# One order of two split steps and one softmax step in a two-block transformer kernel

## The chip, the cores and the metric

The kernel runs on one core of a Trainium2 chip. The figure of merit is the device time of one execution in microseconds, as the median of several runs. Beside it stands one execution that the hardware profiler recorded. All views and rows in this document come from such a recorded execution.

## The reference, cut to what matters

The kernel computes two transformer blocks on 256 positions of width 2048, with batch 1 and in float32. Nearly all of its work is products of the activations with weight matrices, each of which is read once.

```python
def first_block(...):    # in words: attention in three kinds of heads, w_out, then
    ...
def conv_ffn(h, w_up, conv_w, conv_b, w_down):
    u = h @ w_up                               # 2048 -> 2 x 5632
    up = jnp.pad(u, ((0, 0), (CONV_WIDTH - 1, 0), (0, 0)))
    acc = conv_b
    for j in range(CONV_WIDTH):                # 3 taps
        acc = acc + conv_w[j] * up[:, CONV_WIDTH - 1 - j:CONV_WIDTH - 1 - j + S]
    a, g = jnp.split(acc, 2, axis=-1)
    return (jax.nn.silu(g) * a) @ w_down
def second_block(...):
    y_attn = mla_branch(...)                   # 16 heads, softmax over 256 keys
    y_rnn = rglru_branch(...)                  # 16 blocks of 128 channels
    ...
def rglru_branch(...):
    xc = lax.conv_general_dilated(x_r, ...)    # 4 taps
    r, i = sigmoid(xb @ w_rg_a + b_rg_a), sigmoid(xb @ w_rg_x + b_rg_x)
    a = jnp.exp(log_a)                         # log_a from r and lru_lambda
    b = jnp.sqrt(-jnp.expm1(2.0 * log_a)) * (i * xc)
    _, h = lax.associative_scan(combine, (a, b), axis=1)
    y = h * jax.nn.gelu(y_r)
    return y @ w_rnn_o
```

After these come two gated projections, `w_out_2`, a layer of 16384 experts (all scores `x @ peer_u.T`, the best 16 of each of 8 heads, gates, then the gated sum over `peer_v`), and a last gated projection. A softmax is computed as exp(s - max), a sum, a division and the product with the values.

## The kernel before, in words

**Pieces.** The weights come in 1292 pieces that are split. A whole one has 128 partitions by 1024 float32 (512 KB); some are narrower, with 768 or 512 columns. A few further pieces (a bias table, the first compression weights) are used as loaded. SyncE loads each piece in order into one of 5 raw buffers (L1141). TensorE multiplies in a float32r form, so each piece is split in two: ScalarE copies it, rounded, into `sph`, the upper half (L1471), and VectorE subtracts that from the raw piece and writes `spl`, the lower half (L1749). There are 4 buffers for a pair of halves. A whole piece is then used by 24 matmuls of 256 columns (L1192: upper by upper, upper by lower, lower by upper for 8 blocks of 128 rows), or by 12 of 512 columns (L1376) for the expert values. L1201 is the same product with the operands exchanged.

**One program, five queues.** The program is written once as a list of steps, and each engine then goes through the list and issues its own part of every step, in that order. An engine never takes a later instruction ahead of one that waits. So the place of a step in the list decides only what it stands behind on its own engine. For a piece the list has `take`, `lin` (the matmuls), `give`, then the evacuation of the tile where it is complete (`evac`, mostly VectorE out of PSUM), and one piece later what was deferred with `later` (`taps`, the convolution on VectorE; `glu`).

**Where the split stands.** `place_loads` (L1056) goes through the list once and puts in the `load` and `split` steps. At `give` of piece n it first calls `pump` and only then marks the buffers of piece n free. The split that is put there is therefore that of piece n+3, into the buffer of piece n-1; both halves of it, ScalarE's and VectorE's, stand at this one place, ahead of the evacuation of piece n. The raw buffer counts as free from there on, and its next `load` waits for the lower half.

**Softmax.** `weave` (L458) runs attention jobs in rounds, with weight pieces as fillers between them. A round n has `back` of job n-lag-1 (product with the values, L1329), `trans` of job n-lag (transposes on TensorE, L1311, and a copy), `front` of job n, and then its share of fillers. In `front`, TensorE makes the scores (L1301), VectorE adds the bias and takes the maximum (L1901) and negates it (L1906), ScalarE does the exponential (L1531), and VectorE waits for it, takes the reciprocal (L1908) and multiplies (L1921, L1924). There are four such weaves: 48 and 8 and 16 jobs in the first block, with a lag of 3, 1 and 3, and 32 jobs in the second block, with a lag of 2. A job of the second weave has three parts.

**Stages.** After the attention of the first block (to about 640 us of the span) comes the feed-forward layer (640 to 1430): chunks of eight pairs of `up` tiles (two pieces each, `evac`, `taps`, `glu`, `halves`), and `down` tiles in between. Then come the projections of the second block (1458 to 1640), its attention and recurrence together (to 1945), the gated projections (to about 2403), the expert scores with the selection of the best (to 3243), the expert values (to about 3970) and the last projection. `recurrent(j)` takes two pieces for the convolved input (`xr`: L1671, L1444, `taps` L1760), two for the gate (`yr`: L1671 to L1679 on VectorE, with ScalarE between), and then has the step `rec`: two gate products on TensorE (L1338, L1339), and on VectorE L1977 to L1994, seven instructions and a clear between waits for ScalarE (L1562 to L1574). `project(p)` has six pieces: two of 768 columns for q (evacuated in L1686), one of 768 columns for the rotated part of q (`rope`: four copies on ScalarE, L1437, then L1718 to L1725 on VectorE), two of 512 for k, and one whole one for v (L1201). Three PSUM banks go round for these products.

## Time and profile before

| | |
|---|---|
| median of 3 runs | 4124.8 us (4123.44 to 4126.61) |
| the profiled execution's own time | 4115.08 us |
| its span, first to last instruction | 4113.2 us |
| mean granted clock of TensorE | 0.974 of full |
| PE, PEld, DVE, ACT, POOL busy | 96%, 89%, 62%, 46%, 15% |
| DVE line L1749, lower halves | 1292 instructions, 1543.8 us busy, 1000.3 us idle ahead of them |
| ACT line L1471, upper halves | 1292 instructions, 1315.2 us busy |

The page counts an engine as busy by the instructions it recorded. Matmuls overlap, and their ends are modelled, so a busy share of 100% for PE means that no gap was seen. Idle time "before" an instruction is put down to what ended it. The span runs from 0 to 4113.2 us, and every stretch below is given in it.

### The profile page before, as it was taken

The page shows a single profiled execution, that of the slowest core. Times are in us where ns is not written, and L with a number is a line of the kernel's source. Part 1 is how long each engine was busy: PE and PEld are TensorE (multiplying, and loading weights), DVE is VectorE, ACT ScalarE, POOL GpSimd, SP SyncE. Part 2 cuts the span into 40 slices and gives each one's busy share as a digit, 9 for nine tenths or more (in the row PEclk, how much of TensorE's full clock was granted, in tenths as well). Part 3 has the DMA queues.
Part 4 walks back from the last instruction along what each step waited for, and adds up shares of the span by engine and source line. Part 5 has one row for each costly group of instructions (what it writes and reads, how often), then busy time and mean ns, then how long its engine had stood idle before and what let it go on. Part 6 is the DMA issues. An engine that isn't in the chain of part 4 may idle for free.

```text
span 4113.2 us, 67140 instructions
## 1 busy us (share of the span) xinstructions
PE 3928.4 (96%) x28266; PEld 3664.7 (89%) x28266; DVE 2532.6 (62%) x4344; ACT 1877.4 (46%) x2731; POOL 610.1 (15%) x474
## 2 busy tenths in 40 slices
PE   7999999999999988988999999999999999999998
PEld 7886889999999988887999999999999888888878
DVE  4454466666666677777555567777545455555565
ACT  3333345444444545555444444555444344444454
POOL 1000001000000120000000028888700000000011
PEclk9898999999999999999999999999999999999999
DMA  4432346666665554343656668888876677777744
GB/s 161 157 122 73 104 125 200 203 206 202 203 203 167 157 162 136 127 131 117 190 184 186 186 185 190 206 203 205 217 224 207 195 236 237 230 239 230 237 149 139
DMA packets 266414, 743.47 MB, mean 181 GB/s; under 512 B 60478, under 2 KB 87518, under 8 KB 265983
## 3 DMA queue, kind: packets, MB, share of 16 engines
q1 hardware_dynamic: 215422, 688.69, 54.0%
q0 software_dynamic: 50688, 50.49, 6.0%
q8 instruction: 221, 3.62, 0.4%
q14 instruction: 83, 0.67, 0.0%
HBM read 703.23 MB, written 35.83 MB: 180 GB/s over the span
## 4 chain that ended last, share of the span: by engine, by line
PE 76%; DVE 14%; ACT 6%; issue 2%; POOL 1%; DMA 0%; SPq 0%; DVEq 0%; ACTq 0%; POOLq 0%
PE ps L1192 51%; PE ps L1376 17%; DVE spl L1749 6%; ACT sph L1471 4%; PE ps L1201 2%; DVE t L1760 2%; PE ps L1301 1%; PE ps L1329 1%; DVE t L1671 1%; DVE t L1982 1%; PE ps L1311 1%; PE ps L1253 1%; POOL total L2102 1%; DVE t L1942 0%; ACT t L1550 0%
## 5 line engine op out<-in xcount | busy, mean ns | idle before, releaser
L1192 PE MATMUL ps<-hcat,sph 128*128 128x256 f32 x11840 | 2175.8, 286 | 64.7 <-DVE spl L1749 37.1
L1749 DVE TENSOR_TENSOR spl<-raw,sph 128x1024 fp32r<-128x1024 f32 (+2 forms) x1292 | 1543.8, 1197 | 1000.3 <-ACT sph L1471 999.0
L1192 PEld LDWEIGHTS ps<-hcat,sph 128*128 128x128 f32 x11840 | 1863.6, 194 | 90.4 <-DVE spl L1749 45.3
L1192 PE MATMUL ps<-hcat,spl 128*128 128x256 f32 x5920 | 1684.3, 285 | 0.0
L1471 ACT ACTIVATE sph<-raw 128x1024 fp32r<-128x1024 f32 (+2 forms) x1292 | 1315.2, 1025 | 797.5 <-PE ps L1192 530.2
L1192 PEld LDWEIGHTS ps<-hcat,spl 128*128 128x128 f32 x5920 | 1146.1, 194 | 0.0
L1192 PE MATMUL ps<-t,sph 128*128 128x256 f32 x3488 | 633.7, 284 | 32.2 <-DVE spl L1749 15.1
L1376 PE MATMUL ps<-sph,t 128*128 128x512 f32 x2048 | 646.2, 397 | 9.1 <-DVE t L2067 9.1
L1192 PEld LDWEIGHTS ps<-t,sph 128*128 128x128 f32 x3488 | 542.1, 191 | 40.0 <-DVE spl L1749 19.9
L1192 PE MATMUL ps<-t,spl 128*128 128x256 f32 x1744 | 493.2, 283 | 0.0
L1376 PEld LDWEIGHTS ps<-sph,t 128*128 128x128 f32 x2048 | 386.1, 189 | 102.8 <-DVE t L2067 9.3
L2125 POOL DMA_INDIRECT gates_scratch<-t x256 | 439.4, 1716 | 124.2 <-issue 76.4
L1376 PE MATMUL ps<-spl,t 128*128 128x512 f32 x1024 | 406.1, 397 | 0.0
L2102 POOL TENSOR_TENSOR total<-total,sqs 128x256 f32<-128x256 f32 x98 | 88.3, 901 | 1961.7 <-ACT sqs L1496 1957.8
L1192 PEld LDWEIGHTS ps<-t,spl 128*128 128x128 f32 x1744 | 332.7, 191 | 0.0
L1376 PEld LDWEIGHTS ps<-spl,t 128*128 128x128 f32 x1024 | 193.1, 189 | 46.7
L1459 ACT ACTIVATE t<-t 128x256 f32<-128x256 f32 x128 | 53.4, 417 | 261.8 <-DVE t L1693 261.8
L2135 POOL DMA_DIRECT2D t<-park_scratch x32 | 24.1, 752 | 876.3 <-DVE t L2064 871.6
L1586 ACT ACTIVATE t<-t 128x256 fp32r<-128x256 f32 x128 | 53.6, 419 | 206.6 <-DVE t L2064 206.6
L1531 ACT ACTIVATE t<-t 128x128 f32<-128x128 f32 (+1 forms) x120 | 54.4, 453 | 202.5 <-DVE t L1906 173.9
L1423 ACT ACTIVATE t<-t,vec 128x256 f32<-128x256 f32 x88 | 52.9, 602 | 192.3 <-DVE t L1671 192.3
L1760 DVE SCALAR_TENSOR_TENSOR t<-t,vec 128x255 f32<-128x255 f32 (+2 forms) x224 | 107.6, 481 | 8.3 <-ACT t L1423 4.0
(245 smaller groups left out, 2361.0 us busy)
## 6 DMA issues: line engine op xcount, KB each, us to landing
raw<-in_u_dense SPq DMA_DIRECT2D x256, 512.0 KB, 4.5
raw<-in_peer_v SPq DMA_DIRECT2D x256, 512.0 KB, 4.6
raw<-in_w_up SPq DMA_DIRECT2D x176, 512.0 KB, 4.3
raw<-in_w_down SPq DMA_DIRECT2D x80, 512.0 KB, 4.3
raw<-in_w_in SPq DMA_DIRECT2D x52, 512.0 KB, 4.1
gates_scratch<-t POOLq DMA_DIRECT2D x32, 512.0 KB, 2.9
raw<-in_w_xr SPq DMA_DIRECT2D x32, 512.0 KB, 4.1
raw<-in_w_yr SPq DMA_DIRECT2D x32, 512.0 KB, 3.9
```

The source lines that it names most:

```text
L1192: ins = e.matmul(o, lhsT=a[c][:, j * 128:(j + 1) * 128], rhs=L["x"][d][:, n, :], start=k0 + j + c + d == 0, stop=k0 + j == last and c == 1)
L1201: ins = e.matmul(o, lhsT=L["x"][c][:, n, i * 128:(i + 1) * 128], rhs=a[d][:, j * w:(j + 1) * w], start=n + c + d == 0, stop=n == last and ...
L1376: ins = e.matmul(bank[4 * i + 2 * half + cb].ap, lhsT=c[x][:, i * 128:(i + 1) * 128], rhs=v[y][:, 512 * cb:512 * cb + 512], start=n + x + ...
L1423: e.activation(L["buf"], L["u"], ACT.Identity, bias=vcol("conv_b", n), scale=vcol("conv_w", n)).then_inc(*A.up(("cv", L["id"])))
L1459: e.activation(L["dst"], L["dst"], ACT.Gelu_apprx_tanh).then_inc(*A.up(ev))
L1471: e.activation(spl_ap[p["spl"]][0][:, 0:p["n"]], raw_ap[p["raw"]][:, 0:p["n"]], ACT.Copy).then_inc(*A.up(("hi", s[1])))
L1531: e.activation(b, b, ACT.Exp, bias=c[:, 3:4], scale=scale, accum_out=c[:, 4 + n:5 + n]).then_inc(*A.up(("e", job["id"], n)))
L1586: e.activation(o[0], t, ACT.Copy).then_inc(*A.up(("ch", n)))
L1749: e.tensor_tensor(l[:, 0:p["n"]], raw_ap[p["raw"]][:, 0:p["n"]], h[:, 0:p["n"]].bitcast(fp32), ALU.subtract).then_inc(*V.up(("lo", s[1])))
L1760: e.scalar_tensor_tensor(out=b[:, j:S], in0=L["u"][:, 0:S - j], scalar=w, in1=b[:, j:S], op0=ALU.mult, op1=ALU.add).then_inc(*V.up(("ev", ...
L2102: e.tensor_tensor(into, into, b, ALU.add).then_inc(*G.up(("sqp", N["id"], n, c)))
L2125: e.indirect_dma_start(out=D["gates_flat"], out_offset=bass.IndirectOffsetOnAxis(ap=epos[:, i, c:c + 1], axis=0), in_=gat[:, i, c:c + 1], ...
```

## The change

The step `split` becomes two. `hi` (ScalarE's upper half) is put where the split is pumped. `lo` (VectorE's lower half) is held back in a list of one: `lows(1, ...)`, called at each `take`, lets all but the newest go, and those that the taken piece needs. The raw buffer counts as free where `lo` stands. At `give` of piece n the buffers are now marked free before `pump`, so `hi` of piece n+4 stands there, and waits for the last matmul of piece n. `lo` of piece n+3 stands at `take` of piece n+1, behind the evacuation of piece n. In `weave`, the last part of `front` becomes a step of its own, `shares` (the reciprocal and the product), put behind the `front` of the next job, and the second weave gets a lag of 2. A branch for pieces with `cut` 2, on GpSimd, goes; no piece has it.

```diff
--- before.py
+++ after.py
@@ -458,7 +458,7 @@
     def weave(jobs, front, back, fillers, lag=2):
         todo = [list(f) + [0, None][len(f) - 2:] for f in fillers]
         rounds = len(jobs) + lag + 1
-        now = [None]
+        now, behind = [None], []
 
         def advance(n, most, due):
             while most > 0 and (todo or now[0]):
@@ -479,10 +479,14 @@
                 back(jobs[n - lag - 1])
             if lag <= n < len(jobs) + lag:
                 transposed(jobs[n - lag])
+            if 0 < n <= len(jobs):
+                behind.append(jobs[n - 1])
             if n < len(jobs):
                 while any(f[3] is not None and f[3] <= n for f in todo + [now[0]] * (now[0] is not None)):
                     advance(n, 1, True)
                 front(jobs[n])
+            while behind:
+                step("shares", behind.pop(0))
             left = sum(f[1] for f in todo) + (now[0][1] if now[0] else 0)
             advance(n, -(-left // (rounds - n)), False)
         while todo or now[0]:
@@ -551,7 +555,7 @@
         todo.append((to_k(D["w_in"], 22 + j, j, room), 2))
         if j % 2:
             todo.append((to_v(3 + j // 2, 128 * (j - 1), room), 4))
-    weave(jobs, front, back, todo, 1)
+    weave(jobs, front, back, todo, 2)
 
     step("mark", "h_read")
     h_free = [("P", "h_read"), ("V", "h_read")]
@@ -1058,6 +1062,13 @@
         raw_busy, spl_busy = [False] * NRAW, [False] * NSPL
         raw_free, spl_free = [None] * NRAW, [None] * NSPL
         n = {"load": 0, "split": 0, "cut": 0, "take": 0}
+        held = []
+
+        def lows(most, need=-1):
+            while held and (len(held) > most or held[0] <= need):
+                p = pieces[held[0]]
+                raw_free[p["raw"]], raw_busy[p["raw"]] = ("lo", held[0]), False
+                made.append(("lo", held.pop(0)))
 
         def pump():
             moved = True
@@ -1082,22 +1093,26 @@
                         n["cut"] += 1
                         p["spl"], p["spl_free"] = b, spl_free[b]
                         spl_busy[b] = True
-                        made.append(("split", n["split"]))
-                        raw_free[p["raw"]], raw_busy[p["raw"]] = ("lo", n["split"]), False
+                        made.append(("hi", n["split"]))
+                        held.append(n["split"])
                         n["split"] += 1
                         moved = True
         for s in steps:
             if s[0] == "take":
                 if n["split"] <= n["take"]:
                     pump()
+                while n["split"] <= n["take"]:
+                    lows(len(held) - 1)
+                    pump()
                 n["take"] += 1
+                lows(1, s[1])
             elif s[0] == "give":
-                pump()
                 p = pieces[s[1]]
                 if p["cut"]:
                     spl_free[p["spl"]], spl_busy[p["spl"]] = ("used", s[1]), False
                 else:
                     raw_free[p["raw"]], raw_busy[p["raw"]] = ("used", s[1]), False
+                pump()
             else:
                 made.append(s)
         return made
@@ -1463,7 +1478,7 @@
 
         for s in steps:
             k = s[0]
-            if k == "split":
+            if k == "hi":
                 p = pieces[s[1]]
                 if p["cut"]:
                     q.wait_ge(*done(("land", s[1])))
@@ -1741,7 +1756,7 @@
         e.tensor_tensor(gfa[:, :], vcol("norm_final", 0, 16), vcol("attn_norm_2", 0, 16), ALU.mult).then_inc(*V.up(("gfa",)))
         for s in steps:
             k = s[0]
-            if k == "split":
+            if k == "lo":
                 p = pieces[s[1]]
                 if p["cut"] == 1:
                     h, l = spl_ap[p["spl"]]
@@ -1904,12 +1919,16 @@
                 q.wait_ge(*V.now())
                 if len(parts) == 1:
                     e.tensor_scalar(c[:, 3:4], c[:, 0:1], -scale, None, ALU.mult).then_inc(*V.up(("mx", id_)))
-                    q.wait_ge(*done(("e", id_, 0)))
-                    e.reciprocal(c[:, 7:8], c[:, 4:5]).then_inc(*V.up())
                 else:
                     e.tensor_reduce(c[:, 3:4], c[:, 0:len(parts)], AX, ALU.max, negate=True
                                     ).then_inc(*V.up(("mx", id_)))
-                    q.wait_ge(*done(("e", id_, len(parts) - 1)))
+            elif k == "shares":
+                job = s[1]
+                parts, c, id_, nk = job["parts"], job["c"].ap, job["id"], (job["i"] + 1) * 128
+                q.wait_ge(*done(("e", id_, len(parts) - 1)))
+                if len(parts) == 1:
+                    e.reciprocal(c[:, 7:8], c[:, 4:5]).then_inc(*V.up())
+                else:
                     e.tensor_reduce(c[:, 7:8], c[:, 4:4 + len(parts)], AX, ALU.add).then_inc(*V.up())
                     q.wait_ge(*V.now())
                     e.reciprocal(c[:, 7:8], c[:, 7:8]).then_inc(*V.up())
@@ -2087,13 +2106,7 @@
     def gpsimd_program(e, q):
         for s in steps:
             k = s[0]
-            if k == "split" and pieces[s[1]]["cut"] == 2:
-                p = pieces[s[1]]
-                h, l = spl_ap[p["spl"]]
-                q.wait_ge(*done(("hi", s[1])))
-                e.tensor_tensor(l[:, 0:p["n"]], raw_ap[p["raw"]][:, 0:p["n"]], h[:, 0:p["n"]].bitcast(fp32),
-                                ALU.subtract).then_inc(*G.up(("lo", s[1])))
-            elif k == "sq" and s[2]:
+            if k == "sq" and s[2]:
                 _, N, n, c, key, b, before = s
                 into = N["twice"][1] if c else total
                 q.wait_ge(*done(("sqa", N["id"], n, c)))
```

## Rows read from the trace of the kernel before

**Rows 1.** The page, part 1: busy us, share of the span, instructions.

```profile
PE 3928.4 (96%) x28266; PEld 3664.7 (89%) x28266; DVE 2532.6 (62%) x4344; ACT 1877.4 (46%) x2731; POOL 610.1 (15%) x474
```

**Rows 2.** Table by stretch: us; busy PE, PEld, DVE, ACT, POOL; PE clock; DMA; GB/s.

```profile
640.00:1430.00 790.00, 760.90 (x6249) 750.70 (x6249) 495.58 (x710) 351.85 (x460) 25.48 (x41) 0.99 0.62 192
1458.00:1640.00 182.00, 165.89 (x1295) 162.62 (x1294) 130.03 (x249) 96.51 (x146) 8.06 (x8) 0.96 0.48 149
1640.00:1945.00 305.00, 265.22 (x1933) 245.59 (x1933) 225.13 (x493) 173.26 (x309) 0.00 (x0) 0.95 0.40 125
1990.00:2400.00 410.00, 410.00 (x3458) 410.00 (x3457) 230.16 (x275) 183.11 (x230) 13.98 (x14) 1.00 0.61 186
```

**Rows 3.** Waits of PE, 640 to 1430: who waited for whom, us, times, longest.

```profile
PE ps L1192 <- DVE spl L1749: 24.9, 27, 1.8
```

**Rows 4.** Waits of DVE, 640 to 1430.

```profile
DVE spl L1749 <- ACT sph L1471: 209.7, 194, 1.9
```

**Rows 5.** Timeline of DVE, 883 to 897: start, us, instruction, [idle before, releaser].

```profile
883.36 0.42 DVE L1671 TENSOR_TENSOR t<-ps,rt 128x256 f32<-128x256 f32 x1
...
890.62 1.23 DVE L1749 TENSOR_TENSOR spl<-raw,sph 128x1024 fp32r<-128x1024 f32 x1 [1.62 <-ACT sph L1471]
891.76 1.00 DVE L1760 SCALAR_TENSOR_TENSOR t<-t,vec 128x255 f32<-128x255 f32 x2
...
896.24 0.42 DVE L1671 TENSOR_TENSOR t<-ps,rt 128x256 f32<-128x256 f32 x1
```

**Rows 6.** Timeline of ACT, 883 to 897.

```profile
889.03 0.60 ACT L1423 ACTIVATE t<-t,vec 128x256 f32<-128x256 f32 x1 [2.73 <-DVE t L1671]
```

**Rows 7.** The chain that ended last, 860 to 1000: start, us, what.

```profile
920.10 57.19 PE ps L1192 x480
```

**Rows 8.** Waits of PE, 1458 to 1945: the first and last of nine rows, and one between.

```profile
PE ps L1192 <- DVE t L1686: 13.2, 6, 3.2
...
PE ps L1192 <- DVE t L1994: 8.2, 1, 8.2
...
PE ps L1201 <- DVE t L1718: 1.0, 2, 0.5
```

**Rows 9.** Waits of DVE, 1458 to 1945.

```profile
DVE spl L1749 <- ACT sph L1471: 48.2, 55, 2.1
DVE t L1908 <- ACT t L1531: 21.4, 32, 2.2
```

**Rows 10.** Timeline of DVE, 1540 to 1557: one recurrence to the next.

```profile
1540.26 0.42 DVE L1671 TENSOR_TENSOR t<-ps,rt 128x256 f32<-128x256 f32 x1
...
1548.32 0.43 DVE L1994 SCALAR_TENSOR_TENSOR t<-t 128x256 f32<-128x256 f32 x1
...
1556.68 0.42 DVE L1671 TENSOR_TENSOR t<-ps,rt 128x256 f32<-128x256 f32 x1
```

**Rows 11.** Timeline of PE at 1539, 1582 and 1587.

```profile
1539.35 0.67 PE L1338 MATMUL ps<-t 128*128 128x256 f32 x2 [2.70 <-DVE t L1760]
...
1582.38 0.77 PE L1192 MATMUL ps<-t,sph 128*128 128x256 f32 x2 [3.22 <-DVE t L1686]
...
1587.64 0.41 PE L1201 MATMUL ps<-sph,t 128*128 128x256 f32 x1
```

**Rows 12.** Timeline of ACT and DVE, 1581 to 1589: the rotated part of q.

```profile
1581.54 1.57 ACT L1437 ACTIVATE t<-ps 32x256 f32<-32x256 f32 x4
...
1585.46 0.42 DVE L1725 TENSOR_TENSOR t<-t 128x256 f32<-128x256 f32 x1
```

**Rows 13.** Table by stretch, three short ones behind stalls of PE.

```profile
1649.80:1656.40 6.60, 4.83 (x18) 4.50 (x19) 4.86 (x11) 2.44 (x6) 0.00 (x0) 0.50 0.37 122
...
1555.00:1558.00 3.00, 2.28 (x16) 2.20 (x17) 2.45 (x6) 0.86 (x2) 0.00 (x0) 1.00 0.49 142
774.00:779.00 5.00, 4.63 (x27) 4.63 (x28) 4.96 (x8) 2.09 (x4) 0.00 (x0) 0.68 0.88 276
```

**Rows 14.** Timeline of ACT, 2398 to 2404: the last tiles ahead of a norm.

```profile
2398.08 1.06 ACT L1471 ACTIVATE sph<-raw 128x1024 fp32r<-128x1024 f32 x1 [1.76 <-PE ps L1192]
```

## The prediction

> **What bounds the kernel now.** I read the busy shares first. TensorE (PE) is busy 96% of the span and its weight loads 89%, VectorE (DVE) 62%, ScalarE (ACT) 46% [rows 1]. So TensorE is the bound on the whole, and only its gaps and its slow clock can be won. The table by stretch says where those are [rows 2]. From 1990 to 2400 us TensorE has no gap and the full clock. In the feed-forward stretch, 640 to 1430, it is busy 760.9 of 790.0 us. In the two stretches with the recurrence, 1458 to 1945, it is busy 165.9 + 265.2 = 431.1 of 487.0 us at a clock of 0.95 to 0.96. Between 2410 and 3965 I found no gap but one at a change of stage, so nothing can be won there.
>
> The waits name the cause. In the feed-forward stretch TensorE waits 27 times, 24.9 us in all, for a lower half [rows 3], and VectorE waits 194 times, 209.7 us, for the upper half that ScalarE has yet to make [rows 4]. In the recurrence nine rows of waits sum to 55.1 us [rows 8]; 8.2 us of them are the end of the stage (the release by L1994), which leaves 46.9. VectorE itself stands still there for 48.2 us before lower halves and for 21.4 us between the exponential and the reciprocal [rows 9].
>
> **The feed-forward stretch: a gain of 31 us.** A pair of `up` tiles takes VectorE from 883.36 to 896.24, 12.88 us [rows 5]. Its four pieces are 96 matmuls; at 57.19 / 480 = 0.119 us each [rows 7] TensorE needs 11.4 us, or 2.86 per piece. So VectorE sets the pace of the pair, and eight pairs use up the lead of the splits. In those 12.88 us VectorE stands still in two waits of 1.62 us for an upper half, of which one is shown [rows 5]: the half stands on ScalarE behind the convolution of the tile (L1423, 0.60 us, which waits for VectorE) [rows 6]. With the change the upper half is made one piece earlier than the lower, and these waits go. I follow one pair in the new order, with time 0 at the end of its predecessor's last matmul. VectorE: evacuation to 0.5, a lower half (1.23) to 1.7, two taps (1.00 for both [rows 5]) to 2.75. ScalarE now stands in the upper half that waits for the next piece's matmuls (2.9) until 3.95, then does the silu. VectorE: product to 4.85, lower part of the product to 5.8, a lower half to 7.0, evacuation to 7.45, lower half to 8.7, taps to 9.7, lower half to 10.95. That ends before 11.4, so TensorE sets the pace. The tightest lower half is ready at 7.0 and used at 8.6. So the 27 waits go. Each is 0.16 us longer than shown, as the matmul ahead is drawn 0.28 us long and the next could follow after 0.12: 24.9 + 27 x 0.16 = 29 us. The clock was 0.68 for 5 us behind one of them [rows 13], 1.6 us lost; I count 2. Ends: 0 if the waits only move to ScalarE, 33 if every wait and clock loss goes.
>
> The Trainium skill (Perfetto Trace Analysis, Optimization Strategy) says that a gap which repeats regularly on the engine that should be full can mean too few buffers for the next tile. Taken so, the regular gap would stay, as the change adds no buffer and holds a raw one longer. The trace speaks against it, since the releaser is VectorE's work and not a load [rows 3]; as a rival it stands below.
>
> **The recurrence: a loss of 17 us.** Here the new place of the lower half costs. Before, the lower half of piece n+3 stands ahead of the evacuation of piece n, now behind it. Where piece n is the last of a `recurrent`, VectorE's evacuation and the step `rec` are one chain with waits inside: from 1540.26 to 1548.32 + 0.43 = 1548.75, 8.5 us [rows 10]. Now ScalarE also does the upper half of piece n+4 (1.06 us, as in [rows 14]) right after piece n and ahead of its square, 0.6 us of which VectorE sees: 9.1 us. Then comes the lower half, 1.2 us. TensorE has by then the gate products, 1.0 us (from 1539.35, half a microsecond for each pair of matmuls [rows 11]), and two pieces.
> - Recurrence after recurrence: TensorE has 1.0 + 5.7 us of work, the lower half comes after 10.3, a stall of 3.6. The period is 9.1 + 1.2 + 5.7 (the two pieces after the stall) = 16.1 us, against 1556.68 - 1540.26 = 16.4 now [rows 10]. No change. With softmax jobs between, where VectorE now also waits for exponentials, I expect small gains, and 5 us for the last two.
> - Projection after recurrence, eight times: the first pieces are short (18 matmuls, 2.1 us), so TensorE has 1.0 + 4.3 us and waits until 9.1 + 0.9 = 10.0 for the third piece: 4.8 us, against 3.22 us now, where the first three pieces are through and a PSUM bank is missing [rows 11]. Then the rotated part: ScalarE does its copies (1.57 us [rows 12]) behind an upper half of 1.06 us that it had done earlier before, VectorE its four instructions (of 0.42, 1.7 together; the last is shown [rows 12]), and then the lower half and the evacuation that v needs, 1.6 us. Piece v begins 17.8 us after the gate products; now it is 15.9, from 1571.8 to 1587.64 [rows 11]. I take +1.8 us each, a little less where jobs lie between: +14, less the 5 us of the last two recurrences: +9.
> - The clock. Behind a stall of about 5 us it stood at 0.50 for 6.6 us, behind one of 2.5 us it stayed at 1.00 [rows 13]. More of the new stalls are over 3 us: some five more episodes of 3.4 us at half speed, 1.7 us each: +8.
>
> Sum +17. Ends: if only VectorE's waits counted, half of TensorE's 46.9 us and some 9 us of its clock loss would go: -32. If each of the 16 recurrences had the stall of 4.8 us, with a clock fall of 1.7 behind it, the stretch would be at 16 x 6.5 = 104, against 46.9 + 17 now: +40. I take the value between by the pieces followed above.
>
> The Trainium skill (TensorE: Matmul & The Clock Gate, Architectural detail: the array is 16x 32x32, not 1x 128x128) says that ScalarE's and VectorE's queues are strictly first in, first out. That is the rule against this change: nothing lets the lower half pass the chain. By it the order in the recurrence is as sketched, +17; a queue that let it pass would give the -32. The trace agrees: VectorE stands 1.62 us before a lower half with the taps of the same tile behind it, and runs those only afterwards [rows 5].
>
> **The smaller edits: a loss of 6 us.** At the ends of two norms ScalarE stands in the upper half until the last matmul is through, for 1.06 us more, and does the second last tile (L1482 and the square) only then; now the upper half is through by 2399.1, before that matmul [rows 14]: 1.5 us each, 3. Near the tables of the first block an upper half waits for its load ahead of a copy that TensorE needs: 2. One for the selection in the expert scores, where ScalarE's exponential now stands behind one more upper half; the lower half there keeps about a microsecond. The deferred division costs VectorE nothing (same instructions), and takes away the 21.4 us of [rows 9], which are in the sum above; in the first block VectorE is not late. The lag of 2 spreads the same fillers over 11 rounds instead of 10: nothing, within 2 us either way. Loads: the raw buffer is freed some 2 to 4 us later, with 7 us left to the upper half that needs the piece, and a landing takes 4.3 us (page, part 6): hidden. SyncE's order of loads stays. The GpSimd branch was never taken.
>
> **Sum.** -31 + 17 + 6 = -8 us, on the profiled execution's own time of 4115.1: 4107. The median of the runs shown is 9.7 us above that execution, so I predict 4124.8 - 8 = 4117.
>
> **Rivals.**
> - Both stretches gain. For it: VectorE loses 48.2 + 21.4 us of waits in the recurrence. Against: the chain of 9.1 us ahead of a lower half. -31 - 32 + 6 = -57: 4068.
> - The late lower half costs more than the feed-forward gains. It decides in `rec`: from +25 us there the kernel is not faster. With +40: -31 + 40 + 6 = +15: 4140. For it: a lower half is now one whole evacuation closer to its use. Against: before, the same engine was the pace of the stage in another way.
> - The feed-forward gap stays, as ScalarE now waits for the piece's end before the silu: 0 + 17 + 6: 4148. Against: 11.4 - 10.95 = 0.4 us of room in the pair, and 1.6 us at the tightest lower half.
>
> **How the numbers follow.** The forecast has 0.45, the first rival 0.25, the second 0.22, the third 0.08. A measurement tells 0.2%, 8.2 us. My forecast lies on that bound (4116.6), with its own range 4100 to 4133: half of it is faster. Faster: 0.22 + 0.25 = 0.47. Same: 0.21 + 0.04 = 0.25. Slower: 0.28. The range 4072 to 4148 leaves out part of the first rival and the worst of the others.
>
> **What would show it.** Right: in 640 to 1430 no wait of TensorE for `spl` and a VectorE wait for `sph` near nothing; waits of TensorE for `spl` behind L1994, 16 of them at 2 to 5 us; an unchanged pace from 1990 to 3965. Wrong: `spl` waits in the feed-forward stretch, or a stretch from the first projection to the last recurrence well under its 487 us.

## The result, and where the time went

The changed kernel takes 4137.35 us (median, 4126.34 to 4142.58), the kernel before beside it on the same chip 4120.31 us. The ratio is 1.0038 with a 95% interval of 1.0029 to 1.0047: slower by 17 us. The forecast was 4117 us, 8 us faster. The time lies close to the rival in which the late lower half costs more than the feed-forward gains (4140 us). The profiled executions are 4137.35 us after and 4115.08 us before; the latter is 5 us faster than its median, so differences between the two traces come out some 5 us worse than those between the medians.

The page of the kernel after, part 1, against [rows 1], and its row of lower halves in part 5:

```profile
PE 3936.8 (95%) x28266; PEld 3678.5 (89%) x28266; DVE 2455.5 (59%) x4344; ACT 1899.7 (46%) x2731; POOL 615.8 (15%) x474
...
L1764 DVE TENSOR_TENSOR spl<-raw,sph 128x1024 fp32r<-128x1024 f32 (+2 forms) x1292 | 1517.2, 1197 | 29.4 <-ACT sph L1486 26.6
```

VectorE stands still for 29.4 us in all ahead of its lower halves. In 640 to 1430 us alone it was 209.7 us before [rows 4]. So the change does what it says, and the time is lost elsewhere. In the feed-forward VectorE now stands still for other things (68.2 us for ScalarE's silu in L1961, 159.5 us for TensorE's products in L1680 and L1686), but TensorE waits for VectorE only 4.0 us in all (the rows below). The table by stretch of the kernel after (columns as in [rows 2]; its stages lie at other times than before):

```profile
640.00:1430.00 790.00, 776.36 (x6426) 772.12 (x6426) 519.39 (x762) 389.61 (x515) 48.63 (x66) 0.99 0.64 201
1445.00:1627.00 182.00, 151.52 (x1112) 148.54 (x1111) 116.26 (x221) 85.83 (x129) 13.16 (x8) 0.90 0.40 128
1627.00:1964.00 337.00, 287.78 (x2099) 268.72 (x2098) 235.82 (x522) 187.98 (x329) 0.00 (x0) 0.95 0.40 124
2009.00:2400.00 391.00, 391.00 (x3297) 391.00 (x3296) 208.91 (x262) 173.44 (x217) 17.11 (x10) 1.00 0.59 185
```

The feed-forward stretch holds 6426 matmuls where it held 6249 [rows 2]. The first recurrent stretch holds 1112 at a clock of 0.90 where it held 1295 at 0.96. From 2009 us on nothing has changed.

Stages that shift against each other are best compared piece by piece. ScalarE makes the same 1292 upper halves in every version of this kernel. The start of the k-th of them, less the same start in the kernel before, is the time gained or lost so far. The halves are counted from 0. Half 120 falls at 570 us of the kernel before (some 70 us ahead of the feed-forward), 400 at 1399 us (end of the feed-forward), 580 at 2017 us (past the recurrent block), 1291 at 4085 us. The differences between these points, in us, worked out so from the profiled executions, with minus for a gain:

```
                                    first   feed-    recurrent  rest    to the
                                    block   forward  block              last half
after                               +16.9   -34.6    +36.4      +1.2    +19.9
e1 softmax only                     -11.5    +0.7     +3.0      -0.4     -8.2
e2 pieces only                      +25.7   -34.1    +43.0      -0.4    +34.2
e3 pieces in feed-forward only       -6.1   -37.4     +4.0      -0.6    -40.1
e4 lower half ahead of copies       +22.0   -36.9    -10.5      +1.4    -24.0
e5 by stage                          -8.0   -39.1     -9.8      +1.3    -55.6
e6 longer weave only                 +3.0    +1.5     -1.4      -0.4     +2.7
e7 late lower half only             -13.9   -22.8    +94.9     +45.9   +104.1
e8 early upper half only            +44.5    +3.3    +28.0      +8.0    +83.8
e9 no half right behind its load    -13.7   -37.9     -7.4      +1.3    -57.7
e10 by stage, first block held       -8.8   -36.2     -7.5      +1.3    -51.2
```

Executions with the same code in the first block (e1, e3, e5) differ there by some 5 us, so a difference of that size in one cell is nothing.

**Feed-forward.** TensorE's waits in the kernel after, 640 to 1412 us, in full:

```profile
PE ps L1207 <- POOL total L2115: 5.8, 1, 5.8
PE ps L1207 <- DVE t L1833: 3.1, 1, 3.1
PE ps L1207 <- DVE XT L1680: 0.9, 3, 0.4
```

No row names `spl`; the 24.9 us of [rows 3] are gone.

**Recurrent block.** The same view from 1445 to 1964 us, against [rows 8]:

```profile
PE ps L1207 <- DVE spl L1764: 52.5, 15, 5.3
PE ps L1216 <- DVE spl L1764: 10.4, 7, 2.7
PE ps L1207 <- DVE t L2013: 8.7, 1, 8.7
PE ps L1344 <- DVE t L1952: 3.2, 1, 3.2
```

Before, TensorE's longest wait by cause here was for a free PSUM bank (13.2 us, released by the evacuation L1686, now L1701). Now it waits for lower halves, 62.9 us. One recurrence in the timeline of VectorE:

```profile
1540.48 0.43 DVE L2013 SCALAR_TENSOR_TENSOR t<-t 128x256 f32<-128x256 f32 x1
1540.82 2.35 DVE L1764 TENSOR_TENSOR spl<-raw,sph 128x1024 fp32r<-128x1024 f32 x2
1543.09 0.42 DVE L1686 TENSOR_TENSOR t<-ps,rt 128x256 f32<-128x256 f32 x1
...
1558.61 0.43 DVE L2013 SCALAR_TENSOR_TENSOR t<-t 128x256 f32<-128x256 f32 x1
```

and of TensorE:

```profile
1542.10 0.74 PE L1207 MATMUL ps<-hcat,sph 128*128 128x256 f32 x2 [3.67 <-DVE spl L1764]
...
1560.23 0.80 PE L1207 MATMUL ps<-hcat,sph 128*128 128x256 f32 x2 [4.02 <-DVE spl L1764]
```

with the table row of the stretch right behind that stall:

```profile
1542.20:1545.60 3.40, 3.40 (x16) 3.40 (x17) 3.33 (x6) 0.60 (x1) 0.00 (x0) 0.50 0.66 216
```

The last instruction of the recurrence ends at 1540.91. Two lower halves stand behind it, and 0.1 us after the first of them ends TensorE goes on, after 3.67 us. The granted clock is then 0.50 for 3.4 us. The next recurrence ends 18.1 us after this one.

**First block.** TensorE's waits for ScalarE, 20 to 450 us:

```profile
PE ps L1280 <- ACT t L1535: 7.9, 1, 7.9
PE ps L1344 <- ACT t L1556: 3.9, 3, 3.0
PE ps L1207 <- ACT t L1529: 3.0, 1, 3.0
PE ps L1257 <- ACT t L1529: 2.9, 1, 2.9
```

The timeline of ScalarE shows what stood ahead of the first two:

```profile
97.44 1.06 ACT L1486 ACTIVATE sph<-raw 128x1024 fp32r<-128x1024 f32 x1 [9.42 <-DMA raw<-in_w_kdup]
98.51 1.28 ACT L1535 ACT_TABLE_LOAD   x1
99.80 0.21 ACT L1535 ACTIVATE t<-ps 128x45 f32<-128x45 f32 x1
...
366.21 1.06 ACT L1486 ACTIVATE sph<-raw 128x1024 fp32r<-128x1024 f32 x1 [2.93 <-DMA raw<-in_w_in]
367.18 0.26 ACT L1556 ACTIVATE t<-ps 128x128 f32<-128x128 f32 x1
```

An upper half waits 9.42 us for its own load. The compression's gelu stands behind it with its input ready (TensorE, which made it, idles from 92.2 us on), and TensorE behind the gelu. At 366 us it is the copy of a transposed matrix. The two waits for L1529, a bias table's copy, are of the same kind: an upper half that waits 3.99 and 4.58 us for its load stands right ahead of each copy. By 330 us of the kernel before the changed kernel is 6.3 us behind, by 415 us 18.3 us.

### The profile page after: what moved, and what is told of

Read it like the earlier page. It is cut to its first block, busy times and chain, and to the rows that moved or that the text cites. A ratio compares the mean times of both kernels' runs of the same rounds, so it can differ in the third digit from the quotient of the medians.

```text
span 4135.5 us, 67145 instructions
## 1 busy us (share of the span) xinstructions
PE 3936.8 (95%) x28266; PEld 3678.5 (89%) x28266; DVE 2455.5 (59%) x4344; ACT 1899.7 (46%) x2731; POOL 615.8 (15%) x474
## 4 chain that ended last, share of the span: by engine, by line
PE 89%; DVE 5%; ACT 3%; issue 1%; DMA 1%; POOL 1%; SPq 0%; DVEq 0%; ACTq 0%; POOLq 0%
PE ps L1207 64%; PE ps L1391 17%; PE ps L1216 3%; PE ps L1316 2%; PE ps L1344 1%; ACT sph L1486 1%; DVE spl L1764 1%; PE ps L1326 1%; DVE t L2001 1%; PE ps L1268 0%; POOL total L2115 0%; DVE hcat L1782 0%; PE ps L1257 0%; ACT t L1452 0%; DVE t L2011 0%
## 5 line engine op out<-in xcount | busy, mean ns | idle before, releaser
L1486 ACT ACTIVATE sph<-raw 128x1024 fp32r<-128x1024 f32 (+2 forms) x1292 | 1335.1, 1035 | 1931.0 <-PE ps L1207 1395.6
L1764 DVE TENSOR_TENSOR spl<-raw,sph 128x1024 fp32r<-128x1024 f32 (+2 forms) x1292 | 1517.2, 1197 | 29.4 <-ACT sph L1486 26.6
L2115 POOL TENSOR_TENSOR total<-total,sqs 128x256 f32<-128x256 f32 x98 | 101.9, 1040 | 2004.0 <-ACT sqs L1511 1159.6
L2086 DVE TENSOR_TENSOR t<-t 128x256 fp32r<-128x256 f32 x128 | 54.4, 425 | 326.3 <-ACT t L1601 326.3
L1708 DVE TENSOR_TENSOR t<-ps,rt 128x256 f32<-128x256 f32 x128 | 54.1, 422 | 210.7 <-PE ps L1207 210.7
L1680 DVE TENSOR_TENSOR XT<-ps,XT 128x256 f32<-128x256 f32 x144 | 60.7, 422 | 149.1 <-PE ps L1207 149.0
L1686 DVE TENSOR_TENSOR t<-ps,rt 128x256 f32<-128x256 f32 x120 | 50.6, 422 | 112.3 <-PE ps L1207 112.3
```

Of the source, the lines that this page charges most:

```text
L1486: e.activation(spl_ap[p["spl"]][0][:, 0:p["n"]], raw_ap[p["raw"]][:, 0:p["n"]], ACT.Copy).then_inc(*A.up(("hi", s[1])))
L1680: e.tensor_tensor(XT[:, n, :], o, XT[:, n, :], ALU.add).then_inc(*V.up(ev))
L1708: e.tensor_tensor(L["dst"], o, N["R"], ALU.mult).then_inc(*V.up(("sc", L["id"], 0)))
L1764: e.tensor_tensor(l[:, 0:p["n"]], raw_ap[p["raw"]][:, 0:p["n"]], h[:, 0:p["n"]].bitcast(fp32), ALU.subtract).then_inc(*V.up(("lo", s[1])))
L2086: e.tensor_tensor(o[1], t, o[0].bitcast(fp32), ALU.subtract).then_inc(*V.up(("cl", n)))
L2115: e.tensor_tensor(into, into, b, ALU.add).then_inc(*G.up(("sqp", N["id"], n, c)))
```

## Experiments

All changes to pieces are in `place_loads`, which writes the order of loads, halves and uses. The softmax part is the step `shares` and the longer lag that it needs: with a lag of 1 the transposes of a job would stand ahead of its division. Ratios are against the kernel before on the same chip. `...` in a cut stands for lines left out.

**e1, the softmax part alone.** Pieces as before:

```diff
                         held.append(n["split"])
+                        lows(0)
 ...
             elif s[0] == "give":
+                pump()
                 p = pieces[s[1]]
 ...
-                pump()
```

> Only the softmax part of the change is kept: the division one job later, and the last stage of heads one round longer. Pieces are cut and their halves made as in the kernel before. Theory A (the first block's 17 us are lost because ScalarE queues an upper half, waiting for its load's landing, ahead of a copy or an exponential that TensorE needs; the division itself is free): within 4 us of the kernel before, the stage to 440 us no later than before by over 3 us, and the VectorE idle time behind the exponential (21.4 us between 1458 and 1945 us, rows 9) gone without a gain. Rival B (the first block's 17 us come from the later division and the longer weave): 4120 + 15 = about 4135, with the 17 us lost by 440 us and nothing gained or lost after it.

Measured: 4107.0 us, ratio 0.9966 (0.9953 to 0.9978), 13.5 us faster. Both theories are wrong: A had it free but without a gain, B had it as the loss. The gain comes before 415 us: up to 330 us of the kernel before the profiled execution is ahead by 0.4 us, by 415 us it is ahead by 13.9.

**e2, the part on pieces alone.** `shares` in its old place behind `front`, the lag of the last heads at 1:

```diff
                 front(jobs[n])
-            while behind:
-                step("shares", behind.pop(0))
+                step("shares", jobs[n])
```

> Only the part of the change on weight pieces is kept: VectorE's half one piece later, the next upper half ahead of the outputs' copies. The softmax is as before. Theory A: the whole of the change's difference, 4120 + 17 = about 4137, by three terms: +15 to +17 before 440 us, -35 in the feed-forward, +36 in the recurrent block. Rival B (the later division cost the 17 us of the first block): about 4120, with the stage to 440 us as in the kernel before.

Measured: 4150.02 us, ratio 1.0069 (1.0053 to 1.0086). All losses belong to this part; rival B falls. Theory A had 4137, 13 us too low by the gain that it did not see in the softmax part. The two parts add up: 0.9966 x 1.0069 = 1.0035, against 1.0038.

**e3, pieces in the feed-forward only.** A step `policy` switches the placing; its arguments say whether a lower half is held back, whether buffers come free before the placing, and (for e5) whether `lows(1)` runs at `give`:

```diff
+    step("policy", True, True, False)
     FF = []
...
     step("fence", "block2")
+    step("policy", False, False, False)
```

> The softmax part as in the change, and the part on pieces in the first feed-forward stage alone; everywhere else both halves are made at once and the buffers freed after, as before. Theory A: the gain without the losses: 4120 - 35 = about 4085 (4080 to 4090), TensorE's wait for VectorE's half gone in the feed-forward and 47 + 8 us in the recurrent block as before (rows 8). Rival C (the time won in the feed-forward is given back whatever the rest does, as slower clock or as loads that come too late in the next stage): above 4100.

Measured: 4070.04 us, ratio 0.9873 (0.9857 to 0.989). It is 15 us better than theory A says, by the 13.5 us that e1 found. The feed-forward's gain of 37 us is not given back later, so C falls.

**e4, the lower half in front of the copies and the recurrence.** One line more at `give`:

```diff
                 pump()
+                lows(1)
```

> As the changed kernel, but VectorE's half of the third piece ahead is queued as soon as a piece is done, ahead of that piece's outputs' copies and recurrence, and no longer behind them; ScalarE's half still runs one piece further ahead than before. Theory A (in the recurrent block it is the half queued behind the recurrence that makes TensorE wait longer): the 36 us there fall to 0 to 10, the feed-forward keeps its 35, the first block keeps its loss of 17: 4120 + 17 - 35 + 5 = about 4107 (4098 to 4115). Rival D (the recurrent block loses because ScalarE's next upper half, which waits for TensorE to end a piece, now stands ahead of its copies, so that VectorE's rope and recurrence start late): the 36 us stay, about 4137.

Measured: 4092.06 us, ratio 0.9923 (0.9907 to 0.994). The recurrent block went from +36.4 to -10.5 us by this line alone, more than A allowed (its whole range was 4098 to 4115). The first block keeps its loss. Rival D falls: ScalarE's half still runs one piece further ahead here, and in the recurrent block nothing is lost by it. TensorE's waits of 1440 to 1970 us in this kernel:

```profile
PE ps L1208 <- DVE t L1702: 13.5, 6, 3.2
PE ps L1208 <- POOL rt L2116: 10.7, 1, 10.7
...
PE ps L1208 <- DVE spl L1765: 4.4, 3, 2.4
```

The wait for `spl` is 4.4 us instead of 62.9. After the same recurrence TensorE's wait is this one, against 3.67 us:

```profile
1540.26 0.50 PE L1208 MATMUL ps<-hcat,sph 128*128 128x256 f32 x2 [0.79 <-DVE spl L1765]
```

**e5, by stage.** The first block's pieces as before; from the feed-forward to the end as in e4 (the step stands ahead of the feed-forward and again ahead of the second block):

```diff
+        held, hold, early, ahead = [], False, False, False
...
+    step("policy", True, True, True)
```

> Softmax part as in the change; the first block's pieces as before; from the feed-forward on ScalarE's half one piece further ahead, and VectorE's half of the third piece ahead queued in front of the piece's copies and recurrence. The three terms measured apart so far, if they add: -14 (softmax part) -37 (feed-forward) -10 (recurrent block with the lower half in front) = 4120 - 61 = about 4059 (4052 to 4066). Rival C (time won in one stage is given back in another, by the clock or by loads): 4070 or more.

Measured: 4059.68 us, ratio 0.985 (0.9836 to 0.9863). The three terms add.

**e6, the longer weave alone.** The kernel before with one number changed:

```diff
-    weave(jobs, front, back, todo, 1)
+    weave(jobs, front, back, todo, 2)
```

> The kernel before with one edit: the last stage of heads runs one round longer (the outputs' product two jobs after the scores instead of one), the softmax's division in its old place behind the same job's exponential. Theory A (the softmax part gains by the longer stage, which spreads the projections over one round more, so that TensorE isn't left with short products at half clock for 41 us at 359 us): 4120 - 14 = about 4107, and under 15 us at half clock between 355 and 405 us. Rival B (the gain is the division that no longer holds VectorE): about 4120, the 41 us at half clock as before.

Measured: 4117.59 us, ratio 0.9994 (0.9985 to 1.0003). The longer stage alone is worth nothing, so theory A falls and the gain of e1 needs the later division (which was not run without the longer stage). Where it comes from, the tables of 358 to 390 us show. The kernel before:

```profile
358.00:390.00 32.00, 31.62 (x96) 16.74 (x97) 14.73 (x67) 8.79 (x31) 0.00 (x0) 0.52 0.00 1
```

e6:

```profile
358.00:390.00 32.00, 31.60 (x96) 16.83 (x97) 14.75 (x67) 8.79 (x31) 0.00 (x0) 0.53 0.00 1
```

e1:

```profile
358.00:390.00 32.00, 30.06 (x129) 17.04 (x129) 17.46 (x75) 11.39 (x39) 0.00 (x0) 0.84 0.06 19
```

TensorE is busy in all three. It does 96 short products in 32 us at a granted clock of 0.52, and 129 at 0.84. What came right ahead of the slow stretch, in the timeline of the kernel before, VectorE:

```profile
357.15 0.16 DVE L1908 RECIPROCAL t<-t 128x1 f32<-128x1 f32 x1 [0.67 <-ACT t L1531]
...
357.68 0.28 DVE L1933 COPY t<-ps 128x128 f32<-128x128 f32 x1
```

and TensorE:

```profile
358.02 0.43 PE L1329 MATMUL ps<-t 128*64 128x128 f32 x2 [0.80 <-DVE t L1933]
```

VectorE waits 0.67 us for the exponential, divides, and only then copies the transposed weights that TensorE waits for. In e1 the same place reads:

```profile
357.17 0.15 DVE L1922 TENSOR_SCALAR t<-t 128x1 f32<-128x1 f32 x1
357.24 0.15 DVE L1931 RECIPROCAL t<-t 128x1 f32<-128x1 f32 x1
```

The reciprocal follows without a wait, for the job before, and TensorE has no pause there. Over 358 to 390 us its clock stays higher. The gain is about what the clock gives back: between 355 and 405 us TensorE is at half clock for 41.0 us in the kernel before and for 10.2 in e1, and half of the 30.8 us between them is 15. But that the pause of 0.80 us sets off the slow stretch is not shown, and two more traces speak against it as the only cause. e3 and e5 above run the same instructions in the first block as e1, and no wait of TensorE stands in them between 345 and 376 us, and yet both fall to half clock at 368 us, for 20.5 us. e3:

```profile
368.00:388.00 20.00, 18.38 (x50) 9.58 (x50) 6.04 (x28) 5.27 (x18) 0.00 (x0) 0.50 0.00 1
```

So half clock comes with these short products without any such pause. The stretches of 41 us and more come only behind one of 0.80 us or longer; whether it is the pause that makes them long stays open.

**e7, the late lower half alone.** Buffers come free behind the placing again, so ScalarE's half has its old lead:

```diff
             elif s[0] == "give":
+                pump()
                 p = pieces[s[1]]
 ...
-                pump()
```

> As the changed kernel, but a piece's buffers come free behind the next upper half, as before, so ScalarE's half is no further ahead than before and VectorE's half, still one piece later than ScalarE's, is one piece nearer to its use. Theory A (VectorE's wait for ScalarE's half is what the feed-forward loses; the upper half behind a load's landing costs in the first block; the lower half behind the recurrence costs in the recurrent block, more with a piece less of lead): first block -14 (the softmax part's gain and no loss), feed-forward -35, recurrent block +36 and 2.9 (a piece of TensorE's work) for each of some 15 recurrences = +80: about 4150 (4135 to 4165). Rival E (it is the extra piece of ScalarE's lead that gives the feed-forward its 35): 4185, the feed-forward as before.

Measured: 4219.23 us, ratio 1.0234 (1.0217 to 1.0251). Stage by stage A's order of things holds, but not its sizes. The first block loses nothing (-13.9, the softmax part's gain). The feed-forward gains 22.8, not 35. The recurrent block loses 94.9, and another 46 us go in the stages after it. TensorE's waits for `spl` in e7 in 640 to 1450, 1450 to 2000 and 2000 to 3000 us:

```profile
PE ps L1207 <- DVE spl L1764: 16.8, 18, 2.3
...
PE ps L1207 <- DVE spl L1764: 113.4, 26, 7.0
...
PE ps L1207 <- DVE spl L1764: 21.4, 33, 1.9
```

A lower half with one piece of lead is too late in some places even where no recurrence stands ahead of it.

**e8, the early upper half alone.** Each lower half right behind its upper one:

```diff
                         held.append(n["split"])
+                        lows(0)
```

> As the changed kernel, but VectorE's half is queued right behind ScalarE's half of the same piece; both run one piece further ahead than before. Theory A: the first block loses as in the changed kernel (4120 - 14 + 31), VectorE's waits for ScalarE's half stay in the feed-forward (over 150 us) and its 35 us are not gained, the recurrent block loses nothing or gains 10: about 4130. Rival E (the extra piece of lead alone hides these waits, whichever order): feed-forward -35, about 4100.

Measured: 4204.71 us, ratio 1.0203 (1.0188 to 1.0219). Rival E falls: in the feed-forward nothing is gained (+3.3 us). VectorE's wait there, 640 to 1450 us:

```profile
DVE spl L1765 <- ACT sph L1487: 256.0, 208, 6.5
```

But A expected 4130, 75 us less. It had the first block's loss at 31 us over the softmax part; here it is 44.5 + 11.5 = 56. Both halves of a piece now wait for the piece four back to be used, so VectorE's queue stands still as well as ScalarE's: up to 570 us it waits 233.0 us for upper halves, in the kernel after 18.8. In the recurrent block A had no loss or a gain of 10 us, and 28.0 us were lost. There too VectorE waits for upper halves (115.8 us from 1450 to 2000 us, against 49.9 in e4), but TensorE does not wait for a lower half; what lies between was not followed.

**e9, no upper half right behind its load.** e4 and one rule more:

```diff
-                    elif not spl_busy[n["cut"] % NSPL]:
+                    elif not spl_busy[n["cut"] % NSPL] and (must or n["give"] > since[n["split"]] + 1):
```

> As the changed kernel with VectorE's half in front of a piece's copies and recurrence (4092 us as measured), and one rule more: an upper half is placed at the end of a piece only if its load was issued at least two pieces earlier; otherwise it waits one piece more. That bears on the places where whole pieces hold the load buffers (bias tables, compression, doubled keys), nearly all in the first block. Theory A (the first block's loss of 31 us against the softmax part alone is ScalarE standing at an upper half whose load has just been issued, with a copy, a gelu or an exponential queued behind it): TensorE's waits for ScalarE before 450 us (8.5, 3.8, 3.5, 2.7 us) go and the time falls to 4060 to 4068. Rival F (in the first block it is the upper half's wait for TensorE to end the piece before, 168 us in all against 62, that holds the copies and exponentials back): the loss stays, 4088 to 4096.

Measured: 4057.12 us, ratio 0.9847 (0.9829 to 0.9865). The first block goes from +22.0 to -13.7 us, and of TensorE's waits for ScalarE in 20 to 650 us no group is now over 2.1 us in all. One such group is for copies of transposed matrices,

```profile
PE ps L1329 <- ACT t L1559: 2.1, 4, 1.2
```

the other a single wait for attention outputs (`hcat`), which the kernel before has too. Theory A holds and rival F falls, with a gain even 3 us over its range. The recurrent block stays near e4's (-7.4 us against -10.5).

**e10, by stage with the first block held.** e5, with `held, hold, early, ahead = [], True, False, False` at the start.

> As the version by stage (4059.7 us), and VectorE's half one piece later in the first block too, with ScalarE's half where it was before. Theory A (holding VectorE's half is harmless there, since no recurrence is queued ahead of it, and spares its wait; the loss of the first block comes from the earlier upper half alone): 4053 to 4060. Rival B (the piece less of lead brings TensorE's waits for VectorE's half): 4065 or more.

Measured: 4059.28 us (4052.1 to 4072.01), ratio 0.9854 (0.9831 to 0.9876), the same as e5. Holding the lower half is harmless in the first block, and brings nothing there. So the first block's loss comes from the earlier upper half alone, which e7 says too.

e5, e9 and e10 are the same within their intervals, and all beat both kernels: 1.5% under the kernel before.

## Why the prediction was wrong, step by step

- **What bounds the kernel: right.** What the change won or lost lay in TensorE's gaps and clock before 2017 us, but for 1.2 us, and 2009 to 2400 us had none of either.
- **Feed-forward, -31: right.** It was -34.6, with no `spl` wait left. The pair followed held. What was credited to the split of the two halves in time needs both edits, though: the late lower half alone gives 22.8 (e7), the early upper half alone nothing (e8). The Trainium skill (Perfetto Trace Analysis, Optimization Strategy) says that a regular gap can mean too few buffers. Here it did not: the number of buffers stayed and the gap went, from 24.9 us to no row.
- **Recurrence, +17: the mechanism right, the size half.** It was +36.4. This is the step that put the forecast on the wrong side, together with the first block below. Its parts are measured by the times at which the recurrences (L1994, now L2013) end. Seven pairs that follow at once have a loss of 1.3 and 3.0 us for the first two, then gains in four of five, -2.7 in sum, where "no change" and -5 for the last two stood: near enough. In the eight with a projection between, the distance grew by 5.9, 5.1, 4.4, 3.5, 4.9, 2.3, 1.8 and 1.3 us, 29.2 in sum, where +14 and most of the clock's +8 stood. And 10 us were lost before the first recurrence had ended, where nothing stood, because no `rec` is ahead of a lower half there. Nearly half of them, 4.7 us, are lost by 1467 us of the kernel before, at the change of stage; e4 (3.6) and e3 (3.7) lose them too, with the lower half placed otherwise, and the cause stays open. Another 3.4 us are lost at one place, and e4 does not lose those: VectorE's small instructions of the step `lambda`, 5.6 us of them one behind the other, are a chain of the same kind as a recurrence. The timeline of VectorE in the kernel after:

```profile
1516.79 0.17 DVE L1965 TENSOR_SCALAR t<-t 128x16 f32<-128x16 f32 x1
...
1522.41 2.35 DVE L1764 TENSOR_TENSOR spl<-raw,sph 128x1024 fp32r<-128x1024 f32 x2
```

  They hold a lower half for 5.6 us, and TensorE waits 5.3 us, the longest of the fifteen waits above (2.4 us in e4). The step "here the new place of the lower half costs" was asked of one kind of work behind which it now stands, and not of all.
- **The projections.** The forecast had the order right and missed how it ends. ScalarE and VectorE in the kernel after, and then TensorE:

```profile
1583.05 1.06 ACT L1486 ACTIVATE sph<-raw 128x1024 fp32r<-128x1024 f32 x1 [5.53 <-PE ps L1207]
1584.13 1.57 ACT L1452 ACTIVATE t<-ps 32x256 f32<-32x256 f32 x4
```

```profile
1585.74 0.42 DVE L1733 TENSOR_TENSOR t<-ps,cst 128x256 f32<-128x256 f32 x1 [5.18 <-ACT t L1452]
...
1587.34 1.22 DVE L1764 TENSOR_TENSOR spl<-raw,sph 128x1024 fp32r<-128x1024 f32 x1
```

```profile
1588.61 0.38 PE L1216 MATMUL ps<-sph,t 128*128 128x256 f32 x1 [2.71 <-DVE spl L1764]
```

  Behind the first stall of 4.87 us a second of 2.71 follows, and v begins 20.0 us after the gate products (1568.6), where the forecast had 17.8: the upper half that waits for the end of a piece holds the rotated copies, these hold VectorE for 5.18 us, and the lower half of v stands behind them. The Trainium skill (TensorE: Matmul & The Clock Gate, Architectural detail: the array is 16x 32x32, not 1x 128x128) has both engines' queues as strictly first in, first out; the trace agrees, by these 5.18 and 2.71 us, and I had not followed the rule through this last step.
- **The clock, +8.** By the trace's record of the granted clock TensorE was at half clock for 55.5 us of 1420 to 1970 before, and for 85.3 after: (85.3 - 55.5) / 2 = 15 us, if TensorE was busy in them. The count of stalls was about right: leaving out the ends of stages, there are ten over 3 us against four, and five more were forecast. But the time at half clock rose by 29.8 us and not by 5 x 3.4 = 17: five of the falls last 6.8 us (three before, ends of stages left out), and two come with stalls of 2.98 and 2.68 us. This is also most of why the first recurrence after a recurrence takes 18.1 us and not the 16.1 of the forecast (whose terms add to 16.0): 3.4 us at half clock are 1.7 us.
- **Smaller edits, +6: wrong, and two errors hid each other.** The first block alone was +17. "An upper half waits for its load ahead of a copy that TensorE needs: 2" was the right mechanism with a price far too small: six waits, 17.7 us in all, and 112.6 us at half clock up to 450 us, against 60.4 in e1; together the first block takes 16.9 + 11.5 = 28 us more than e1's, and e9 gives all of it back. The step counted one such place at the bias tables and none at the compression, the doubled keys or the heads. "The deferred division costs nothing" left out that it could gain: "in the first block VectorE is not late" is refuted by the 0.80 us pause at 358.02, and with the later division the kernel is 13.5 us faster (e1). That the gain is in TensorE's clock is measured, that it is due to this pause is not.
- **Sum.** -34.6 + 36.4 + 16.9 + 1.2 = +19.9, where -31 + 17 + 6 stood. Of the 28 us of error 19 are in the recurrent block and 15 in the first (16.9 against 2), less 4 in the feed-forward and 3 in the rest. By the medians the change cost 17 us and the error is 25. The rival at 4140 named the place and the sign right, and had the recurrence at +40. That its total is within 3 us is partly luck: it had 2 us where the first block lost 17, and the kernel before measured 4120.3 where 4124.8 stood in the sum.

## What to carry to other kernels

When an instruction is moved behind others in an in-order queue, list everything that will now stand ahead of it, in every stage, and for each the wait inside it; here the feed-forward, followed piece by piece, gained as forecast, and the recurrent block and the first block, followed less closely, lost more. In this kernel one more piece of lead on the feeding engine paid when the lower half stood ahead of the long chains and no upper half stood right behind its own load: two small edits (e4's and e9's) turned +17 us into -62. Where one schedule gains in a stage and loses in others, let the placing differ by stage and test the terms apart; here they added within 2 us.

## What the hardware showed that I had not expected

With short products TensorE can be busy nearly all the time and still be at half clock, for much longer than any pause it makes. In the kernel before a wait of 0.80 us stands ahead of 32 us at a granted clock of 0.52, close to the lower of its two levels (1.2 GHz), with TensorE busy for 31.62 of them; in e1, without that wait, the same stretch has 0.84, and the kernel is 13.5 us faster. In the changed kernel ScalarE's wait for a load (2.93 us at 366.21) stands ahead of the same products, and the slow stretch is back:

```profile
368.00:400.00 32.00, 31.63 (x93) 16.79 (x92) 14.65 (x69) 8.82 (x31) 0.00 (x0) 0.50 0.00 1
```

In e9, where that wait is gone, 358 to 390 us has 0.84 again. But e3 and e5 have no wait there and still 0.50 from 368 to 388 us, so a pause is not needed for the fall. What sets it off, and how long it lasts, these runs don't tell.
